# Spreading the projection matmuls of the next delta head over all 48 steps of four slots

**Profiler page.** How to read it: one execution, slowest core, us unless ns; L and a number is a source line. 1 busy time by engine, 2 the same in 40 slices (tenths; PEclk the granted TensorE clock), 3 DMA queues, 4 the chain that set the end, 5 groups by cost and what they waited for, 6 DMA issues and landing times.

```text
span 2185.2 us, 37731 instructions; the slowest of 8 cores (2166.7 to 2185.2 us)
## 1 busy us (share of the span) xinstructions
PE 1758.4 (80%) x12356; PEld 1090.3 (50%) x12356; DVE 995.3 (46%) x2401; ACT 687.0 (31%) x1535; POOL 564.8 (26%) x814
## 2 busy tenths in 40 slices
PE   2217788888788888898788658968999999999982
PEld 0114565666556555664343314535666656666541
DVE  1516566676666767564666782372222210000024
ACT  1214455463545546443343331253111110000000
POOL 0122456454545545451000000230101011010111
PEclk9558879798897979898788658979999999999996
DMA  9896845554554555222332306878565698655896
GB/s 252 132 169 100 138 78 99 90 95 77 91 93 81 84 93 99 45 52 52 46 64 38 55 13 176 138 150 166 98 105 98 106 149 163 103 98 99 132 171 186
DMA packets 93480, 233.54 MB, mean 107 GB/s; under 512 B 9584, under 2 KB 46704, under 8 KB 93296
## 3 DMA queue, kind: packets, MB, share of 16 engines
q0 software_dynamic: 47808, 173.63, 49.0%
q1 hardware_dynamic: 45488, 57.51, 9.2%
HBM read 385.62 MB, written 19.08 MB: 185 GB/s over the span
## 4 chain that ended last, share of the span: by engine, by line
PE 62%; DVE 13%; DMA 9%; issue 8%; POOL 3%; ACT 2%; SPq 1%; DVEq 0%; another core or an unknown queue 0%; POOLq 0%; ACTq 0%
PE ps_f L1001 14%; PE ps_j L1941 5%; PE ps_j L1962 5%; PE ps_f L1941 4%; PE ps_i L1152 4%; DMA wb<-w_ada 4%; PE ps_f L1962 4%; PE ps_j L1167 4%; PE ps_i L1941 2%; PE ps_g L1962 2%; PE ps_g L1941 2%; DMA wb<-w 2%; PE ps_i L1962 2%; DMA x<-xT 2%; PE ps_f L1923 1%
## 5 line engine op out<-in xcount | busy, mean ns | idle before, releaser
L1001 PE MATMUL ps_f<-hT,wb 128*128 128x512 bf16 (+1 forms) x2240 | 495.8, 364 | 12.0 <-DVE yk L1652 9.2
L1001 PEld LDWEIGHTS ps_f<-hT,wb 128*128 128x128 bf16 x2240 | 215.3, 105 | 162.7 <-issue 53.3
L453 POOL DMA_DIRECT2D wb<-w x156 | 82.8, 531 | 612.9 <-PE ps_j L1941 106.1
L2074 DVE TENSOR_TENSOR rt<-rl 128x384 bf16<-128x384 f32 x128 | 71.4, 558 | 251.3 <-ACT rl L2009 251.3
L1268 ACT ACTIVATE qq<-ps_i 128x512 fp32r<-128x512 f32 x160 | 95.6, 598 | 211.8 <-PE ps_i L1152 211.4
L1602 DVE CAST pr<-ps_j 128x512 fp32r<-128x512 f32 x128 | 88.3, 690 | 98.6 <-PE ps_j L1167 98.4
L1941 PE MATMUL ps_j<-h,wb 128*128 128x384 bf16 x688 | 117.6, 329 | 7.5 <-ACT h L2003 6.9
L1962 PE MATMUL ps_j<-rt,wb 128*128 128x384 bf16 x704 | 120.9, 326 | 3.0 <-DMA wb<-w 3.0
L874 POOL TENSOR_TENSOR sdc<-sr,egh 128x256 f32<-128x256 f32 x112 | 71.0, 634 | 201.7 <-DVE sr L1585 195.1
L1980 ACT ACTIVATE sqt<-ft 128x384 bf16<-128x384 f32 x32 | 16.7, 523 | 336.8 <-DVE ft L2045 336.8
L1941 PE MATMUL ps_f<-h,wb 128*128 128x384 bf16 x672 | 112.8, 326 | 0.0
(11 more groups left out here) (382 smaller groups left out, 3451.8 us busy)
## 6 DMA issues: line engine op xcount, KB each, us to landing
wb<-w POOLq DMA_DIRECT2D x156, 512.0 KB, 5.3
wb<-w_ada POOLq DMA_DIRECT2D x96, 512.0 KB, 7.4
wb<-w_in POOLq DMA_DIRECT2D x56, 512.0 KB, 6.1
bc<-scr_rows SPq DMA_DIRECT2D x64, 192.0 KB, 5.1
wb<-w_out POOLq DMA_DIRECT2D x22, 512.0 KB, 7.5
x<-xT SPq DMA_DIRECT2D x4, 2560.0 KB, 40.5
x<-xT SPq DMA_DIRECT2D x4, 1536.0 KB, 20.7
x_d<-x SPq DMA_DIRECT2D x2, 3072.0 KB, 19.9
```

The lines of the kernel that those rows point to most:

```text
L453: e.dma_start(wb(i)[:].rearrange("p k n -> p (k n)"), wsrc[key[0]][key[1]]).then_inc(sem('w%d' % (i % NR)), 16)
L1001: ins = e.matmul(PS[bank][:, 0:wd], wb(i)[:, kc, :], hT[:, kc, c0:c0 + wd], start=kc == 0, stop=kc == 15)
L2074: e.tensor_tensor(RT[c // 16][:, c % 16, part(p)], r, r, ALU.mult).then_inc(sem('rt'), 1)
```

**Timings so far.**

- time, median of 3: 2182.65 us (2182.54 to 2184.81)
- profiled execution, time / span of its slowest core: 2186.73 / 2185.2 us
- spans of the cores: 2166.7 to 2185.2 us
- busy share PE / DVE / ACT / POOL: 80% / 46% / 31% / 26%
- projection matmuls (L1001): x2240, 495.8 us busy
- chain that ended last: PE 62%, DVE 13%, DMA 9%, issue 8%, POOL 3%, ACT 2%

**Computes.**

```python
proj = h @ w_in
aqkv = conv_centred(aqkv, conv_w)            # 3 taps along time
aq, ak, av = jnp.split(jax.nn.silu(aqkv).astype(f32), 3, axis=-1)
aq = l2norm(aq.reshape(bn, t, H_A, DK_A)); ak = l2norm(ak.reshape(bn, t, H_A, DK_A))
...
# gated_delta_chunked, for each head and direction
a_mat = lower + jnp.eye(CHUNK)               # unit lower triangular, 64 x 64
sol = lax.linalg.triangular_solve(a_mat, rhs, left_side=True, lower=True, unit_diagonal=True)
def step(s, xs):
    v_new = u_i - w_i @ s
    o = qg_i @ s + attn_i @ v_new
    s = s * jnp.exp(gl_i) + kd_i.T @ v_new
    return s, o
...
ya = rmsnorm(oa_f + flip(oa_b), norm_a) * jax.nn.silu(ag)
```

**Modification.** The 16 matmuls of each group no longer go four to a step. A quota gives each step of a slot its number of projection matmuls: 2, 5, 2, 5, 1, 5, 2, 5, 2, 5, 1, 5, which makes 40 a slot and 160 for the head's 48 steps; a step can hold the end of one group and the start of the next. What reads a group moves with its end: the convolution parts, the SiLU of k and q (steps 22 and 23 to 27 and 28), GpSimd's squares (23, 24, 26, 28 to 28, 29, 31, 33), the norm items (28, 30, 32, 34 to 30, 32, 34, 42), the SiLU of v (41 to 43), that of the gate (42 and 43 to each group's end, steps 44 and 48) and the transposes of k (42, 44 to 46, 48). The mLSTM heads' groups keep their steps.

```diff
-FILLG = []
+QUOTA = (2, 5, 2, 5, 1, 5, 2, 5, 2, 5, 1, 5)
+FILLG, FILLAT = [], {}
 for _h in range(8):
     for _i, (_k, _s) in enumerate((('k', 'E'), ('k', 'B'), ('k', 'A'), ('q', 'B'), ('q', 'A'), ('v', 'E'), ('v', 'B'), ('v', 'A'), ('g', 'B'), ('g', 'A'))):
-        FILLG.append(((_k, _h, _s), TA(4 * _h - 5, 0) + 4 * _i, 4))
+        _cum = [sum((QUOTA * 4)[:_u]) for _u in range(49)]
+        _us = [_u for _u in range(48) if _cum[_u + 1] > 16 * _i and _cum[_u] < 16 * _i + 16]
+        for _u in _us:
+            _lo, _hi = max(_cum[_u] - 16 * _i, 0), min(_cum[_u + 1] - 16 * _i, 16)
+            FILLAT.setdefault(TA(4 * _h - 5, 0) + _u, []).append(((_k, _h, _s), _lo, _hi))
+        FILLG.append(((_k, _h, _s), TA(4 * _h - 5, 0) + _us[0], _us[-1] - _us[0] + 1))
...
+NW = (30, 32, 34, 42)
-    TITEM += [(_w + 28 + 2 * _i, ('n', _h, _i)) for _i in range(4)]
-    TITEM += [(_w + 42, ('kt', _h, 0)), (_w + 44, ('kt', _h, 1)), (_w + 52, ('vt', _h, 0)), (_w + 54, ('vt', _h, 1))]
+    TITEM += [(_w + NW[_i], ('n', _h, _i)) for _i in range(4)]
+    TITEM += [(_w + 46, ('kt', _h, 0)), (_w + 48, ('kt', _h, 1)), (_w + 52, ('vt', _h, 0)), (_w + 54, ('vt', _h, 1))]
...
-                    for i, (w0, parts) in enumerate(((23, ('kE',)), (24, ('kB',)), (26, ('qB',)), (28, ('kA', 'qA')))):
+                    for i, (w0, parts) in enumerate(((28, ('kE',)), (29, ('kB',)), (31, ('qB',)), (33, ('kA', 'qA')))):
...
     def pe_fill(e, T):
-        if T in FILLAT:
-            g, v, nu = FILLAT[T]
+        for g, lo, hi in FILLAT.get(T, []):
...
-            if v == 0:
+            if lo == 0:
                 loaded(e, i)
                 if GPOS[g] > 0:
                     e.wait_ge(sem(bank + '_fr'), GPOS[g])
-            k = 16 // nu
-            for kc in range(k * v, k * v + k):
+            for kc in range(lo, hi):
                 ins = e.matmul(PS[bank][:, 0:wd], wb(i)[:, kc, :], hT[:, kc, c0:c0 + wd], start=kc == 0, stop=kc == 15)
-            if v == nu - 1:
+            if hi == 16:
                 ins.then_inc(sem(bank + '_ps'), 1)
...
-                        if w != 4 * gi + 4:
+                        g = (kind, h, seg)
+                        if T != GEND[g]:
                             continue
...
-                    if w == 22:
+                    if w == 27:
...
-                    if w == 23:
+                    if w == 28:
...
-                    if w == 41:
+                    if w == 43:
...
-                        if w == 29 + 2 * i:
+                        if w == NW[i] + 1:
...
-                        if w not in (4 * gi + 5, 4 * gi + 6):
+                        g = (kind, h, seg)
+                        if T - GEND[g] not in (1, 2):
                             continue
```

More of the change, by code:

```diff
@@ L119 @@
     _cnt[_i % 2] += 1
-FILLAT = {}
 for _g, _t, _n in FILLG:
-    for _u in range(_n):
-        FILLAT[_t + _u] = (_g, _u, _n)
+    if _g[0][0] == 'b':
+        for _u in range(_n):
+            FILLAT.setdefault(_t + _u, []).append((_g, 16 // _n * _u, 16 // _n * (_u + 1)))
 SEGC = {'E': (0, 512), 'B': (512, 512), 'A': (1024, 256)}
 SEGO = {'B': (0, 512), 'A': (512, 256)}
+NW = (30, 32, 34, 42)
 TITEM = []
@@ L1281, in act_mix @@
                     for gi, (kind, seg) in enumerate((('k', 'E'), ('k', 'B'), ('k', 'A'), ('q', 'B'), ('q', 'A'), ('v', 'E'), ('v', 'B'), ('v', 'A'))):
-                        if w != 4 * gi + 4:
+                        g = (kind, h, seg)
+                        if T != GEND[g]:
                             continue
-                        g = (kind, h, seg)
                         c0, wd = (SEGO if kind == 'q' else SEGC)[seg]
@@ L1306, in act_mix @@
                         e.activation(VSB[:], YV[:], AF.Silu).then_inc(sem('sil'), 1)
-                    for w0, sg in ((42, 'B'), (43, 'A')):
-                        if w == w0:
-                            g = ('g', h, sg)
+                for sg in 'BA':
+                    for h in range(8):
+                        g = ('g', h, sg)
+                        if T == GEND[g] + (0 if sg == 'A' else 0):
                             if h == 0:
@@ L1316, in act_mix @@
                             e.activation(GR[h % 2][:, c0:c0 + wd], PS[GBANK[g]][:, 0:wd], AF.Silu).then_inc(sem(GBANK[g] + '_fr'), 1)
+                h = (n + 5) // 4
+                if h < 8:
+                    w = T - TA(4 * h - 5, 0)
                     for i in range(4):
-                        if w == 29 + 2 * i:
+                        if w == NW[i] + 1:
                             g = ('n', h, i)
@@ L1335, in act_mix @@
                                 e.activation(rv[:, 256:512], rv[:, 256:512], AF.Exp, scale=-0.5, bias=EPSC[:, 2:3]).then_inc(sem('rv'), 1)
-                    for i in range(2):
-                        if w == 43 + 2 * i:
+                for i in range(2):
+                    for h in range(8):
+                        if T == TA(4 * h - 5, 0) + 47 + 2 * i:
                             tfull(e, ('kt', h, i))
@@ L1645, in dve_mix @@
                         y3, x3 = yt.rearrange("p (s t) -> p s t", t=rl), ps.rearrange("p (s t) -> p s t", t=rl)
-                        if w == 4 * gi + 5:
+                        if T - GEND[g] == 1:
                             e.wait_ge(sem('ctr'), 8 * h + gi + 1)
@@ L1664, in dve_mix @@
                     for i in range(4):
-                        if w == 30 + 2 * i:
+                        if w == NW[i] + 2:
                             e.wait_ge(sem('rv'), 4 * h + i + 1)
```

**Effect.** Change in run time: +0.25%.

The changed kernel takes 2189.03 us, the kernel before 2183.95 us beside it (medians); the ratio is 1.0025, 95% interval 1.0013 to 1.0037. So it is slightly slower, by some 5 us, where about 22 us less had been forecast.

The account below looks back on a forecast made before the run. TensorE's in-order queue was taken to set the pace. Per head, 5 us moved plus 1 to 2 us minus 3 us gave 3.2 us net; over seven heads 22 us, hence 2160 us, 2138 to 2182 eight times in ten.

Parts of the forecast that it names:

- moved matmuls: About 27 of a head's 160 matmuls move into the eight steps without projection, whose idle time takes up some 5 us.
- GpSimd's waits and the clock: Ending GpSimd's blocked time, which holds up the scan's state decay, and the clock: 1 to 2 us a head.
- table loads and thinner cover: Last norm between two SiLUs adds two ScalarE loads of 1.28 us; even steps lose cover: minus 3 us a head.
- the first head: Head without a scan beside it: forecast to gain nothing, so only seven heads count.
- GpSimd's term: Squares behind their norm matmul end GpSimd's 44.6 us blocked over 14 waits; with the clock, 1 to 2 us a head.
- The way to the other side: Filled steps wait for DVE and ScalarE, table loads lie on the scan's path: 2195 us; slower given 0.12.
- 32 and 18 us against 35: Losses of 0.1 us in each of 320 steps and 18 us of table loads, against the moved work's 35 us.

**Why the prediction was wrong.**

The forecast was 2160 us, about 22 us less than the kernel before; the kernel came out at 2189.03 us beside 2183.95 us, 0.25% slower. In this part the old spread is the old placement of the projection matmuls, four in each of steps 0 to 39 of a head's 48 and none in the eight behind (the bare steps), and the new spread is the quota of one, two or five in every step.

**The main cause of the measured time: ScalarE's crowded step took back what the rest gave.** In the changed kernel the SiLU of v and the last norm's Ln and Exp fall in the same step, 43 of 48, in the order table load 1.28 us, SiLU 1.27 us, table load 1.28 us, norm. VectorE waits for the norm in its queue with the scan's work behind, and TensorE stands idle 4.0 us once a head. With nothing but that SiLU and the first gate part moved later, to step 45, the kernel took 2163.31 us, 25.7 us less, and the wait was 1.23 us.

**The sum, term by term.** The forecast for a head was 5 us from moved matmuls, 1 to 2 us from GpSimd's waits and the clock, minus 3 us for table loads and thinner cover: 3.2 us less. Measured one on top of the other, as the length of a head: the squares later took it from 95.73 to 92.45 us (3.3 less), the other moved steps without the crowded one to 94.34 (1.9 more), the new spread to 91.90 (2.4 less), the crowded step to 95.49 (3.6 more). That is 0.2 us less in all, and the first head lost 4.0 us once. The shares hold in this order: at the old spread the crowded step costs 1.5 us (94.34 to 95.80) and not 3.6. So the steps that failed are the moved matmuls at 5 us, the other moved steps and the first head, both at nothing; GpSimd's term erred in the change's favour.

**The moved matmuls were worth half of what was forecast.** The step was that the 5 us moved out of filled steps are taken up by idle time in the bare ones (26 matmuls by the quota, where 27 were counted). With the crowded step cleared in both, the old spread took 94.34 us a head and the new one 91.90: 2.4 us, not 5. With the crowded step in place it was 0.3 us. The two terms were added as if they were independent, and they are not: idle time in a bare step is not free to be filled if its length is set by a chain on another engine that the matmuls don't overlap. With and without them the wait for `xb`, the operand that VectorE writes behind the norm, was about 4 us. And steps 22 to 33, which lost 8 matmuls, grew from 23.49 to 25.48 us a slot without the crowded step: 1.1 us of it in waits (idle 3.50 to 4.62 us), the rest at a granted clock of 0.853 in place of 0.949, although fewer matmuls ran.

**The crowded step was foreseen, and its price was about right, but by other terms.** The two added table loads a head are there (50 loads on a core in place of 34 before). They were put with the thinner cover of even steps at 3 us a head, and the crowded step alone cost 3.6. The price left out the 1.27 us SiLU between the loads and the engines that queue behind: TensorE's new waits for ScalarE's results, directly and by way of VectorE, came to 4.2 us a head (2.66 for `xb`, 1.49 for `vns`, ScalarE's operand of the state update), against 4.4 us of waits for VectorE's copy of the state that went. That the figure is near is in part luck.

**The other moved steps were put at nothing.** All moved steps together, without the crowded step and at the old spread, make the kernel before 0.45% faster, and the squares alone 1.17%, so some of the others lose about 0.7%, some 16 us. None was tried alone. A likely one is the SiLU of k, for the wait for `vns` rose from 0.55 to 1.87 us a head. In the changed kernel (timelines of ScalarE and TensorE, core 5) that SiLU, with a table load of 1.28 us ahead of it, stands in front of `vns`, with only two short squares of the output norm between:

```profile
747.10 1.27 ACT L1301 ACTIVATE yk<-yk 128x1280 f32<-128x1280 f32 x1
...
748.86 0.34 ACT L1264 ACTIVATE vns<-ps_s,eglc 128x128 bf16<-128x128 f32 x1
749.35 0.22 PE L1131 MATMUL ps_g<-vns,ktz 128*128 128x128 bf16 x1 [1.23 <-ACT vns L1264]
```

The last norm, now in the bare steps, is another: with the squares alone moved the wait for `xb` was 1.88 us a head, with all steps moved 3.13.

**GpSimd's blocked squares were worth far more than 1 to 2 us a head.** The mechanism was right and its size was not. In the kernel before, two squares stood in GpSimd's queue for a norm matmul not yet issued, 3.2 us at a time on average (44.6 us over 14 waits), with the scan's state decay behind. Moving those two squares alone, three steps later, took the kernel before from 2179.26 to 2153.41 us, 3.3 us for each head's four slots: more than all of the change was forecast to bring. In the changed kernel this wait is gone too; whether its removal is worth as much there was not run.

**The first head did not come out even.** The step was that a head beside no scan gains nothing; it lost. The stretch up to the first slot's end grew from 83.15 to 87.14 us, and with head 0 alone put back the kernel took 2183.65 us, 5.4 us less than the changed one. The later norms and transposes alone, at the old spread, account for 1.1 to 1.4 us of it; the larger part came with the new spread. The two waits that grew are those for the normed k and q and for weights of `w_ada`, and what orders the latter stays open.

**The clock gave nothing.** The gain was read from bare steps at 0.59. In the slot that holds most of them the clock did rise (0.765 to 0.844), and in the one behind (0.799 to 0.844), but the two slots ahead fell (0.904 to 0.861, 0.953 to 0.843), and the mean of all four went from 0.851 to 0.846. The low stretches were spread out with the waits, not removed.

**The way to the other side** was named with filled steps that turn to waiting because even steps have one or two matmuls. That is not the cause: a flat quota of three or four was slower still, 2200.6 us. The table loads in the same sentence were. The terms given there, 32 and 18 us against 35, add up to 2198 us and not to 2195.

The range, 2138 to 2182, was too narrow for two effects of some 26 us each with opposite signs, of which one was forecast at less than half its size.

**What to carry to other kernels.**

Before moving work to fill idle steps, write down for each in-order queue what lands in each step after the move; an operation that needs another function table, put between two that share one, cost here its own 1.27 us and two loads of 1.28 us, and everything queued behind paid. Put an operation behind the step that produces what it needs, on every engine that also carries the critical chain: two squares three steps later were worth 1.2%. Change placement of the filler and the steps of its consumers one at a time, since here a gain and a loss of some 26 us each hid in a result of 5 us.

**What the runs showed of the hardware.**

- A microsecond of TensorE's waiting cost more than itself. Moving the squares took 1.9 us of idle time from a head and shortened it by 3.3 us (95.73 to 92.45); moving the SiLU took 2.5 us and shortened it by 3.6 us (95.49 to 91.90). The rest goes with the granted clock, 0.851 to 0.872 and 0.846 to 0.872: with fewer and shorter waits there was less time at the lower of the two levels, 1.2 GHz. Around the wait of 4.02 us the granted clock was 1.00 in the 6 us ahead and 0.50 in the 4 us behind, and the same matmul took 0.22 us ahead and 0.27 us behind. The Trainium skill's page "TensorE: Matmul & The Clock Gate", Part 1, says the same of the direction: being throttled is the default, and activity releases it.
- Ln and Exp follow each other on ScalarE without a load between (0.69 us, then 0.42 and 0.49 us in the timeline), while SiLU needs one on either side. This agrees with the Trainium skill's page "ScalarE: Activation LUTs", section "Table sets: the hidden batching unit", which has Ln and Exp in one set and advises to batch by set.
